# The memory stage of a one-layer decoder trunk: plain fp32 for the memory values, and another order and form of its transfers

### Which function is being tuned?

```python
def rmsnorm(x, g):
    x32 = x.astype(jnp.float32)
    y = x32 * lax.rsqrt(jnp.mean(x32 * x32, axis=-1, keepdims=True) + EPS)
    return (y * g.astype(jnp.float32)).astype(x.dtype)

# D_MODEL = SEQ = 1024, N_MEM = 256, X_HEADS = 4, D_FF = 2816
h = rmsnorm(x, mix_norm_g[l])
proj = h @ w_in[l]                        # q, k, v of both attentions and two gates
...                                       # differential and dilated attention, gates
x = x + y @ w_out[l]
hq = rmsnorm(x, cross_norm_g[l])
mn = rmsnorm(mem, mem_norm_g[l])
q = (hq @ w_cq[l]).reshape(B, S, X_HEADS, X_HD)
mk, mv = jnp.split(mn @ w_ckv[l], 2, axis=-1)
...                                       # cross-attention into mk, mv
h = rmsnorm(x, ffn_norm_g[l])
a, b = jnp.split(h @ w_up[l], 2, axis=-1)
a = causal_dwconv(a, conv_w[l], conv_b[l])
x = x + (jax.nn.gelu(a, approximate=False) * b) @ w_down[l]
return rmsnorm(x, final_norm_g)
```

### What was edited?

All eight value tiles are multiplied in plain fp32 from the ring slot, 128 columns at a time, with no split of weights or memory tokens. The rows of `columns`, `mem` and the first three weight tiles are loaded in pieces, `mem` from ScalarE's queue; TensorE does the first halves of three key tiles before their second halves. There are seven slots for `x` in place of five and four staging buffers in place of two. `x_by_token` is stored part by part in whole rows of 4 KB and read back in pieces of 512 B, the other way round than before. The parts of `x` are turned at other steps (`X_STEP`). ScalarE rounds only the first two split tiles, and GpSimd makes all low parts. Two tiles of the differential attention come earlier in the ring.

```diff
@@ -112,13 +112,13 @@
 def is_split(n):
 
     if n < W_DIL:
-        return n >= W_MEM + NK
+        return False
     if n < W_DIFF:
         return (n - W_DIL) % 9 in (0, 6)
     return n < W_GATE and (n - W_DIFF) % 6 not in (1, 5)
 
 
-SPLIT_TILES = ([n for n in range(W_MEM + NK, W_DIL)] + [dil_tile("k", 0, h) for h in range(DIL_H)] + [dil_tile("v", 0, h) for h in range(DIL_H)]
+SPLIT_TILES = ([dil_tile("k", 0, h) for h in range(DIL_H)] + [dil_tile("v", 0, h) for h in range(DIL_H)]
                + [n for n in range(W_DIFF, W_GATE) if is_split(n)])
 SPLIT_NO = {n: i for i, n in enumerate(SPLIT_TILES)}
 
@@ -135,7 +135,9 @@
     order.append(("w", W_DIFF + 1))
     for h in range(DIL_H):
         order += [("w", dil_tile("v", g, h)) for g in (1, 2)]
-    return order + [("w", n) for n in range(W_DIFF + 2, W_TAIL)]
+        if h in (1, 2):
+            order.append(("w", W_DIFF + 1 + h))
+    return order + [("w", n) for n in range(W_DIFF + 4, W_TAIL)]
 
 
 RING = ring_order()
...
@@ -153,10 +155,13 @@
 
 GATES_EARLY = 4
 
-X_AFTER = 1
+X_STEP = (2, 3, 4, 5, 6, 7, 9, 10)
+X_AT = {n: k for k, n in enumerate(X_STEP)}
+HALVED = 3
+STAGED = 4
 MEM_BANKS = 3
 
-BY_POOL, BY_DVE, BY_ACT = 2, NK, NK + 2
+BY_ACT = 2
 
 TURN_BLOCK = 32
 PARTS = P // TURN_BLOCK
...
@@ -279,7 +284,7 @@
 def trunk_layer(nc, x, mem, w_stream, columns, ident, lambdas, final_gain, bias_diff, bias_diff_halo, bias_dil, bias_dil_halo, out):
     mk_dram = nc.dram_tensor("mem_keys", [P, NK * MEM], F32, kind="Internal").ap()
     mv_dram = nc.dram_tensor("mem_values", [P, 2 * D], F32, kind="Internal").ap()
-    xt_dram = nc.dram_tensor("x_by_token", [NB, P, D], F32, kind="Internal").ap()
+    xt_dram = nc.dram_tensor("x_by_token", [NK, P, S], F32, kind="Internal").ap()
 
     with ExitStack() as ctx:
         def sb(name, shape, dt=F32, scope=ctx):
...
@@ -367,14 +372,14 @@
         AT = OWN + 2 * HALO
         df_aT = view(12 * S, NB * (OWN + TURN_BLOCK)).rearrange("p (b q) -> p b q", q=OWN + TURN_BLOCK)
 
-        _, mn_hi, mn_lo = phase(("gap0", [P, 10 * S]), ("mn_hi", [P, NK, MEM], F32R), ("mn_lo", [P, NK, MEM], F32R))
+        _, mn_f = phase(("gap0", [P, 10 * S]), ("mn_f", [P, NK, MEM]))
         assert 10 * S + 2 * NK * MEM <= ATTN
         sq_x, acc_x = [view(i * S, S) for i in range(2)], view(2 * S, S)
 
         to_keys = ATTN + RAW * D + 2 * SPLIT * D + 2 * NK * S + NK * Q + S
         _, k_rows = phase(("gap3", [P, to_keys + KEPT_KEYS]), ("k_rows", [P, KEPT_KEYS]))
         _, x_more = phase(("gap2", [P, to_keys]), ("x_more", [P, 2, S]))
-        x_slot = [view(3072, S), view(14336, S), view(15360, S), x_more[:, 0, :], x_more[:, 1, :]]
+        x_slot = [view(3072, S), view(14336, S), view(15360, S), x_more[:, 0, :], x_more[:, 1, :], view(12288, S), view(13312, S)]
         rstd_own = view(0, Q)
 
         _, gates = phase(("gap4", [P, to_keys]), ("gates", [P, 2 * NK, Q]))
@@ -383,9 +388,8 @@
         mem_v = view(8 * S, 2 * D).rearrange("p (j e) -> p j e", j=2)
 
         o_flat = o_all[:, :, :].rearrange("p a b -> p (a b)")
-        _, mn_f = phase(("gap9", [P, ATTN + RAW * D + 2 * SPLIT * D + NK * S - NK * MEM]), ("mn_f", [P, NK, MEM]))
         _, mem_sqs = phase(("gap8", [P, ATTN + RAW * D + 2 * SPLIT * D + 2 * NK * S - NK * MEM]), ("mem_sqs", [P, NK, MEM]))
-        xt_st = [view(4 * S + S * i, S).rearrange("p (b d) -> p b d", b=NB) for i in range(2)]
+        _, xt_st = phase(("gap9", [P, ATTN + RAW * D]), ("xt_st", [P, STAGED, NB, P]))
         lam_rows = o_flat[:, 2 * MEM:2 * MEM + 4 * 64].rearrange("p (i e) -> p i e", i=4)
         lam_tmp = o_flat[:, 3 * MEM:3 * MEM + 2 * 64].rearrange("p (i e) -> p i e", i=2)
         mem_rstd, sq_mem = o_flat[:, 0:MEM], o_flat[:, MEM:2 * MEM]
...
@@ -503,23 +508,17 @@
 
         def by_act(i):
 
-            return BY_POOL <= i < BY_ACT
+            return i < BY_ACT
 
         def rounded(i):
 
             if by_act(i):
-                return w_rounded_act, i - BY_POOL + 1
+                return w_rounded_act, i + 1
             return w_rounded, sum(not by_act(j) for j in range(i + 1))
 
-        def by_dve(i):
-
-            return BY_POOL <= i < BY_DVE
-
         def ready(i):
 
-            if by_dve(i):
-                return w_ready_dve, i - BY_POOL + 1
-            return w_ready, sum(not by_dve(j) for j in range(i + 1))
+            return w_ready, i + 1
 
         def by_part(queries):
 
@@ -561,8 +560,8 @@
                 if kind == "x":
 
                     for stored in xt_out:
-                        sp.wait_ge(stored, 16 * NK // 2)
-                    source = xt_dram[n].rearrange("p (k d) -> p k d", k=NK)
+                        sp.wait_ge(stored, 16 * NK // STAGED)
+                    source = xt_dram[:, :, n * P:(n + 1) * P].rearrange("k p d -> p k d")
                 sp.dma_start(raw[:, i % RAW], source).then_inc(w_in[i % RAW], 16)
 
             def load(n):
...
@@ -608,30 +607,39 @@
                         sp.dma_start(dl_raw[g][rows], by_class[:, 0, DIL_AT[g]:DIL_AT[g] + DIL_N[g]]).then_inc(dil_table_in, 16)
                 sp.dma_start(dl_raw_h, bias_dil_halo).then_inc(dil_table_in, 16)
 
-            def load_mem(i):
-                k = slice(i * NK // 2, (i + 1) * NK // 2)
-                sp.dma_start(mem_x[:, k, :], mem[k].rearrange("k p m -> p k m")).then_inc(mem_in[i], 16)
-
-            sp.dma_start(col[:, :], columns).then_inc(const_in, 16)
-            load_mem(0)
-            fill_ring(0)
-            load_mem(1)
-            fill_ring(1)
+            def first_half(n):
+
+                sp.dma_start(raw[:, n, 0:NK // 2], w_stream[n][:, 0:NK // 2]).then_inc(w_first[n], 16)
+
+            def second_half(n):
+                sp.dma_start(raw[:, n, NK // 2:NK], w_stream[n][:, NK // 2:NK]).then_inc(w_in[n], 16)
+
+            sp.dma_start(col[:, 0:C_GATE], columns[:, 0:C_GATE]).then_inc(const_in, 16)
+            for n in range(HALVED):
+                first_half(n)
+            for n in range(HALVED):
+                second_half(n)
             sp.dma_start(idn[:, :], ident).then_inc(idn_in, 16)
             load_x(0)
-            fill_ring(2)
+            fill_ring(3)
             load_x(1)
+            fill_ring(4)
+            load_x(2)
+            fill_ring(5)
+            load_x(3)
+            sp.dma_start(col[:, C_GATE:], columns[:, C_GATE:]).then_inc(cols_in, 16)
             sp.dma_start(lam_rows.rearrange("p i e -> p (i e)"), lambdas).then_inc(lam_in, 16)
-            fill_ring(3)
-            load_x(2)
-            load_x(3)
-            fill_ring(4)
+            fill_ring(6)
             load_x(4)
-            for k in range(len(x_slot), NK):
-                fill_ring(k)
-                load_x(k)
+            fill_ring(7)
+            load_x(5)
+            fill_ring(8)
+            fill_ring(9)
+            load_x(6)
+            fill_ring(10)
+            load_x(7)
             to_own = RING_AT["w", dil_tile("q", 1, 0)] + RAW
-            for i in range(NK, to_own):
+            for i in range(NK + 3, to_own):
                 fill_ring(i)
 
             sp.wait_ge(pj_ready, FILL["dk", DIL_H - 1] + 1)
...
@@ -741,20 +749,14 @@
                 pool.tensor_scalar(h_own[:, k, :], x_slot[k % len(x_slot)][:, POS_Q:S], col[:, C_MIX + k:C_MIX + k + 1], None,
                                    ALU.mult).then_inc(own_joined, 1)
 
-            pool.wait_ge(mem_scaled, NK)
-            pool.tensor_scalar(mn_hi[:, :, :], mn_f[:, :, :], 1.0, 1.0, ALU.mult, ALU.mult).then_inc(mem_hi, 1)
             pool.wait_ge(const_in, 16)
             copy_own(0)
-            root(mem_rt, mem_ms, 1, mem_root)
-            for k in range(1, NK - 2):
+            root(mem_rt, mem_stat, 1, mem_stat)
+            for k in range(1, NK):
                 copy_own(k)
-            for i in range(BY_POOL):
-                split(SPLIT_TILES[i])
-                copy_own(NK - 2 + i)
             root(x_rt, x_ms, 1, x_root)
             for i, n in enumerate(SPLIT_TILES):
-                if i >= BY_DVE:
-                    split(n)
+                split(n)
                 if i == SPLIT_NO[dil_tile("k", 0, DIL_H - 1)]:
                     clear_queries()
                     dil_tables()
@@ -770,7 +772,7 @@
                 pool.wait_ge(d_rounded, f + 1)
                 pool.tensor_tensor(d_lo[:, f % DOWN_SPLIT, :], down_tile(f), d_hi[:, f % DOWN_SPLIT, :].bitcast(F32),
                                    ALU.subtract).then_inc(d_ready, 1)
-            root(fin_rt, fin_ms, 1, fin_root)
+            root(fin_rt, fin_stat, 1, fin_stat)
 
 
         @block.tensor
...
@@ -849,22 +851,27 @@
 
             pe.wait_ge(const_ok, 4 + DIL_H)
 
-            def mem_keys(n):
+            def mem_keys(n, rows):
                 key = ("mk", n)
-                pe.wait_ge(*loaded(W_MEM + n))
-                wait_bank(key)
-                for k in range(NK):
+                if rows.start == 0:
+                    wait_bank(key)
+                if rows.stop == NK:
```

(137 more changed lines are left out.)

### What does the profiler show before the change?

How to read it: one execution, slowest core, us unless ns; L and a number is a source line. 1 busy time by engine, 2 the same in 40 slices (tenths; PEclk the granted TensorE clock), 3 DMA queues, 4 the chain that set the end, 5 groups by cost and what they waited for, 6 DMA issues and landing times.

```text
span 735.5 us, 12167 instructions; the slowest of 8 cores (721.2 to 735.5 us)
## 1 busy us (share of the span) xinstructions
PE 694.2 (94%) x5049; PEld 644.3 (88%) x5049; DVE 347.1 (47%) x746; ACT 206.8 (28%) x447; POOL 180.9 (25%) x117
## 2 busy tenths in 40 slices
PE   4958998999999979999999999999999999999996
PEld 3958997999979978898888888889999979999995
DVE  0867342233737224455545654454221232677675
ACT  4656202243231001132121322112111123433442
POOL 2350250251700061061034005000100001545452
PEclk9988999999999989999999999999999999999999
DMA  8968459901605650114303103013799968799960
GB/s 243 311 210 256 154 193 313 270 2 29 216 15 191 239 173 29 57 53 178 115 1 115 58 1 115 1 29 108 222 319 318 325 256 272 235 322 319 314 228 29
DMA packets 43542, 125.65 MB, mean 171 GB/s; under 512 B 3936, under 2 KB 15072, under 8 KB 42976
## 3 DMA queue, kind: packets, MB, share of 16 engines
q1 hardware_dynamic: 34592, 117.54, 49.0%
q10 hardware_dynamic: 8896, 7.34, 3.0%
HBM read 118.05 MB, written 6.82 MB: 170 GB/s over the span
## 4 chain that ended last, share of the span: by engine, by line
PE 84%; DMA 6%; DVE 3%; ACT 3%; issue 2%; POOL 1%; SPq 0%; DVEq 0%; POOLq 0%; ACTq 0%
PE ps L1229 17%; PE ps L818 7%; PE ps L901 5%; PE ps L902 5%; PE ps L903 5%; PE ps L800 4%; PE ps L802 4%; PE ps L801 4%; PE ps L974 3%; DMA x_by_token<-attn 3%; PE ps L1040 3%; PE ps L832 3%; PE ps L1078 2%; PE ps L1173 2%; PE ps L961 2%
## 5 line engine op out<-in xcount | busy, mean ns | idle before, releaser
L1229 PEld LDWEIGHTS ps<-xg,tail_raw 128*128 128x128 f32 x832 | 96.3, 190 | 1.4
L1229 PE MATMUL ps<-xg,tail_raw 128*128 128x130 f32 x832 | 97.2, 275 | 0.0
L681 POOL TENSOR_SCALAR w_hi<-raw 128x1024 fp32r<-128x1024 f32 x24 | 28.1, 1172 | 231.3 <-PE ps L903 124.3
L901 PE MATMUL ps<-w_hi,h_hi 128*128 128x256 f32 x256 | 74.1, 289 | 4.4 <-POOL w_lo L683 4.4
L902 PE MATMUL ps<-w_lo,h_hi 128*128 128x256 f32 x256 | 73.6, 288 | 0.0
L903 PE MATMUL ps<-w_hi,h_lo 128*128 128x256 f32 x256 | 73.6, 287 | 0.0
L818 PE MATMUL ps<-h_own,raw 128*128 128x130 f32 x576 | 68.2, 275 | 1.2 <-DVE qp_lo L1489 1.0
L818 PEld LDWEIGHTS ps<-h_own,raw 128*128 128x128 f32 x576 | 66.6, 190 | 2.6 <-issue 2.1
L683 POOL TENSOR_TENSOR w_lo<-raw,w_hi 128x1024 fp32r<-128x1024 f32 x26 | 64.6, 2486 | 10.4 <-ACT w_hi L1870 8.4
L771 POOL TENSOR_TENSOR d_lo<-tail_raw,d_hi 128x1024 fp32r<-128x1024 f32 x22 | 52.9, 2409 | 48.2 <-ACT d_hi L2177 48.2
L1815 DVE TENSOR_TENSOR mm<-cv,ab 128x128 f32<-128x128 f32 x22 | 48.5, 2205 | 25.3 <-ACT cv L2170 25.3
(11 more groups left out here) (296 smaller groups left out, 1460.8 us busy)
## 6 DMA issues: line engine op xcount, KB each, us to landing
tail_raw<-w_stream SPq DMA_DIRECT2D x102, 512.0 KB, 7.6
raw<-w_stream SPq DMA_DIRECT2D x84, 512.0 KB, 5.6
x_by_token<-attn ACTq DMA_DIRECT2D x8, 512.0 KB, 4.9
wk<-w_stream SPq DMA_DIRECT2D x8, 512.0 KB, 10.8
raw<-x_by_token SPq DMA_DIRECT2D x8, 512.0 KB, 4.3
attn<-x SPq DMA_DIRECT2D x6, 512.0 KB, 9.9
attn<-mem SPq DMA_DIRECT2D x2, 512.0 KB, 9.5
x_more<-x SPq DMA_DIRECT2D x2, 512.0 KB, 15.6
```

Source lines behind the costliest of these rows:

```text
L901: pe.matmul(out_ap, hi[:, k, tokens], w_hi[:, place, k, :], start=(k == 0), stop=False)
L1229: last = pe.matmul(ps[:, pair_bank(key), j * Q:(j + 1) * Q], raw_tile(n)[:, k, :], source[:, k, :], start=(k == 0), stop=(k == NK - 1))
```

### How fast was the old version?

| | before |
|---|---|
| time, median of 3 runs | 732.73 us (730.22 to 748.09) |
| the profiled execution, its time | 737.34 us |
| its span (slowest core; all cores 721.2 to 735.5) | 735.5 us |
| PE busy | 694.2 us, 94% |
| DVE, ACT, POOL busy | 347.1, 206.8, 180.9 us |
| chain that ended last | PE 84%, DMA 6%, DVE 3%, ACT 3% |
| granted TensorE clock, 0:40, 40:50, 50:60 us | 1.00, 0.66, 1.00 |
| granted TensorE clock, 60:70, 70:80, 80:90, 90:100 us | 0.78, 0.84, 0.87, 1.00 |
| first matmul of the dilated keys, core 3 (span 721.2), core 0 (730.5), core 5 (735.5) | 88.1, 91.6, 94.46 us |

### What did the forecast say?

TensorE was taken to bound the first stage: start 8, keys 29, values 29, turns 9, sums and spreads 4, leftover waits 3, ending near 82 us, 12 earlier. Later stages keep it: 721 us, range 714 to 729.

### Did it help?

Run time went down by 1.6%.

The kernel took 721.65 us (median of 5 runs, 721.51 to 722.23) against 732.73 us: the ratio is 0.984, with a 95% interval of 0.9813 to 0.9866, so it is faster by 1.6%. Run again beside the kernel before on the same chip, it took 721.15 against 734.68 us, ratio 0.9816 [0.9795, 0.9836]. In some executions of any of these kernels the cores of one die are granted a lower clock and the time is longer; the ratios leave these out.

What follows compares the result with a forecast made beforehand.

Steps and rivals of the forecast that it cites:

- Rebuilding the stage as TensorE's work: First stage, up to the dilated keys: TensorE's work and leftover waits summed, ending near 82 us, 12 earlier.
- The pace of the fp32 values: First stage: 256 fp32 columns over eight k take 3.62 us, eight value groups about 29 us, 5.6 us more.
- the long wait: First stage: TensorE's 7.9 us for ScalarE to empty banks of turned tokens, laid on one 20.19 us store; goes.
- the dropped split: First stage: without the weight split, TensorE's 4.3 us of waits for low weight parts goes.
- The low clock: First stage, 60 to 90 us: reduced granted clock after the waits should go with them, worth some 5 us.
- The next stages follow on TensorE and keep it: After the first stage: later stages keep its gain of 12 us.
- The start: Start of the first stage: first halves of tiles should start TensorE about 2 us earlier.
- GpSimd alone makes the key tiles' low parts: Key tiles in the first stage: GpSimd alone making their low parts may cost 1 us.

### Why was the prediction right in its total, and where its steps missed?

Forecast were 721 us, measured 721.65 against 732.73 us, and 721.15 against 734.68 us in a second batch.

**The main cause.** At the start of the differential scores the changed kernel is 12.6 us ahead (mean of the cores, second batch). 10.0 of them come from the memory stage, 5.0 from the new order of the weight ring, and about 2 are given back between. What the 10.0 consist of was worked out from the two traces; "lost to the low clock" is busy time of TensorE times the part of the clock that was not granted.

| memory stage, us, mean of the cores | before | after |
|---|---|---|
| TensorE idle: start | 9.4 | 7.7 |
| TensorE idle: for copies of turned tokens | 5.8 | 0 |
| TensorE idle: for low parts of the value tiles | 4.4 | 0 |
| TensorE idle: at the first dilated keys | 0.7 | 0.7 |
| lost to the low clock | 6.0 | 1.9 |
| TensorE's work at full clock | 65.5 | 71.6 |
| start of the dilated keys | 91.8 | 81.8 |

The start row holds a few short waits for weights as well, and the rows are rounded. So TensorE idles 11.9 us less and loses 4.1 us less to the low clock, and pays 6.1 us more work for the values in plain fp32.

**Rebuilding the stage as TensorE's work held.** The prediction summed what TensorE has to do (start 8 us, keys 29, values 29, turns 9, sums 4, left-over waits 3) and came to 82 us for the start of the dilated keys, 12 less than 94.46 on that core. It is 81.9 us on that core, and 81.4 on the mean, where the fall is 9.3 us. The work in this sum is 71 us, and 71.6 were measured (65.5 before: 6.1 more, forecast 5.6). The pace of the fp32 values was right as well (7.31 us for two groups against 2 x 3.62). Two small terms missed and cancelled: 11 us of start and waits were allowed, and 8.4 measured; no low clock was, and 1.9 us measured. With the waits gone TensorE bounds the stage, so the sum of its work is nearly the time.

**The store was named as the cause of the long wait, and it is only a part of it.** The prediction took 7.9 us away for the contiguous store and 4.3 for the dropped split, as if each change removed its own wait. With the store's form alone in the kernel before, every wait for a copy was gone and the time fell by 1.1 us only (ratio 0.999 [0.9977, 1.0003]): the waits for low parts rose from 4.4 to 10.0 us, since GpSimd makes two tiles one after the other from the moment the first lands. The one wait hid the other; the dilated keys started 2 us earlier than in the second trace of the kernel before (another chip), which is about what TensorE lost less to the low clock (4.1 us in place of 6.0). The other way round, with the split alone dropped from the kernel before and the old store left in, the waits for low parts were gone and the waits for copies too, but for 0.5 us on one core. And the old store put back into the changed kernel, with its two buffers, brought back waits of 1.3 us on the mean of the cores and put the dilated keys 1.7 us later. In the changed kernel the store is thus worth 1.7 us and not 7.9, and the runs point to the dropped split as what removes both waits. They don't show it: these last two were made on a chip where the kernel before wasn't traced, so that its own waits there aren't known.

**The low clock went for the most part, but not all of its causes.** The prediction laid it on the waits, booked 5 us and expected it gone. 4.1 of 6.0 us went. The rest has another cause: in the changed kernel's slowest core TensorE has no gap from 57 to 82 us, and still its granted clock falls to 0.50 (1.2 GHz) behind 16 records of one-column matmuls with which the tokens' squares are summed (in four windows of 2 us the shares 0.22, 0.50, 0.50 and 0.48 of the clock are missing), and the value products there take 10.30 us in place of 7.31. In this trace it costs 3.4 us on that core, 1.7 on six, and nothing on one, where the clock stayed at 1.00. With seven of eight such sums left out the clock stayed at 1.00 on all cores. The kernel before has the same sums with the same fall behind them, so a part of the low clock that the prediction read after the waits was theirs. Waits do it too: in the kernel with the rows stored, where TensorE was busy for 3.96 us of the ten from 50 to 60, the window's clock was 0.51. The Trainium skill, "TensorE: Matmul & The Clock Gate", section on the HAM clock gate, says that the clock is set by how busy the array has been lately; the trace agrees for the gaps, and shows the fall behind one-column matmuls as well, which the profile calls busy all the time.

**The ring order was left out of the sum.** "The next stages follow on TensorE and keep it", the prediction said. But two weight tiles of the differential attention now come ahead of dilated value tiles in the ring. Before, TensorE waited 2.7 to 4.5 us for the low part of the first differential value tile and ran at half clock behind it; putting the new order alone into the kernel before took 6.2 us off (728.46 against 734.68 us, ratio 0.9912 [0.9881, 0.9943]), 5.0 of them right there. It was four lines of the diff, and the view of waits over the later span would have shown the wait that they remove.

**A part was given back.** The far keys' tiles are loaded once the last dilated key is done, and TensorE waited for them 2.5 us on the mean of the cores in the first trace, against 1.1 before (2.8 against 1.4 in the second). Behind this wait the clock is low: between the dilated keys and the far scores 2.1 us are lost to it in the second trace, against 0.6. The two together come to 2.9 us, against the 2.2 given back. The prediction had no such term.

So the right total is in part luck. The stage that was reckoned came out at 9.3 to 10.0 us on the mean of the cores where 12 were booked from the slowest core; 5 us more came from the ring, unbooked, and 2 were given back, unbooked. The fall in the time of the slowest core (11.1 and 13.5 us) frames the forecast of 12.

**The start** was estimated at 2 us; with the loads whole again, as before, the third key tile ended 1.7 us later, the dilated keys started 1.0 us later and the kernel took 1.5 us longer, with overlapping intervals. That GpSimd alone makes the key tiles' low parts cost no wait, where 1 us was allowed.

**What stays open.** How the memory stage's gain divides: the run with the rows stored shows that its parts don't add up. And whether the stage gains on every chip. Both batches with the unchanged pair of kernels show a gain. But one chip was granted a lower clock, and the kernel before took 750.87 us there. On it the changed kernel with the old ring order took 751.66 us (ratio 0.9999 [0.9984, 1.0015]), and plain values alone took 751.82 (1.0007 [0.9986, 1.0029]), so neither gained anything; the changed kernel itself wasn't run there. An estimate from each core's span and mean clock gives the time lost to the low clock over the whole span (mean of the cores): on that chip 36.0 us before and 36.8 with the change but for the ring order; on the other 9.9 before, 8.4 with the ring order alone and 5.2 with the whole change. Without the part of the ring order, the mean span of the cores fell by 5.9 us on the other chip and rose by 0.3 on this one. Some 4 of these 6 us are clock that is not won back; the rest may be waits that the kernel before does not have there, which isn't shown. Nor is it shown why the longest store in 512 B pieces lands so late beside loads in 4 KB pieces, only that it does.

### What carries over to other kernels?

Where two waits stand one behind the other in a stage, don't expect either's removal to pay alone: sum the work of the engine that will bound the stage, and take the stage's new end from that. Look for every reordering in a diff, however short, and ask the view of waits over the whole span what it could remove. Before a low clock is laid on waits, look at what runs ahead of it: here sixteen records of one-column matmuls were enough on 77 of 80 cores traced. And where the chips differ in clock, measure both kernels unchanged on each before a gain is trusted.

### What did the runs show of the hardware?

The longest store of 512 KB to DRAM took up to 21.3 us in 512 B pieces and up to 11.4 us in rows of 4 KB, while loads ran beside it at some 300 GB/s. That holds for the longest alone: with only the form changed in the kernel before, the longest fell from 18.8 to 9.6 us on the mean of the cores, but the median rose from 6.7 to 8.0, and the shortest took 3.2 us in pieces and 2.9 in rows. The Trainium skill, "DMA: Bandwidth & Descriptors", Specifications, gives 512 B as the least transfer for line rate; here the size still mattered at that bound for the longest store.

The chips differ: in three batches the last fp32 stage, from its first product to its last, took 149.5 us in all kernels traced (149.7 on one core), at a granted clock of 1.00; on another chip it took 163 to 170 us at 0.85 to 0.90. The kernel before took 733 to 735 us on the former and 751 on the latter. A time means something only beside the kernel before of the same batch.
